# Window attention of a hybrid layer: one unit per group of heads, or one per tile of tokens

### What does this kernel compute?

```python
# 1024 tokens in 8 blocks of 128; 8 query heads of 64 in 2 groups of 4, one key and value head per group
k2, v2 = with_prev(k), with_prev(v)                      # a block sees itself and the block before it
s = einsum("bnqkgd,bnskd->bnkgqs", q, k2) * (HEAD_DIM ** -0.5)
s = where(mask, s + bias, -inf)
p = softmax(concatenate([s, sink], -1), -1)[..., :-1]
o = einsum("bnkgqs,bnskd->bnqkgd", p, v2)

proj = u @ w_in                                          # (1024 x 1024) @ (1024 x 2312)
xbc = silu(conv(xbc, conv_w, conv_b))                    # four taps along the tokens, 1024 channels
```

### What was edited?

The score matmuls of both groups of a tile are issued one after the other in turn, group 0 on the rows 0 to 63 and group 1 on the rows 64 to 127, and so are the matmuls of probabilities and values, on the columns 0 to 63 and 64 to 127. The second group gets a place of its own for its turned probabilities, in a part of `zg` that is written only later. The order of work on PE, ACT and DVE goes by tiles instead of units: scores of the tile, one half of the projection, the heads of the tile before, three quarters of the second half, both groups' transposes of the probabilities, and the rest of the second half. The number of matmuls, of their columns and of all other operations stays.

```diff
@@ -245,8 +245,8 @@
         u_hi, raw, w_lo, w_hi = ahead.u_hi, ahead.in_raw, ahead.in_lo, ahead.in_hi
         raw_out, wo_lo, wo_hi = ahead.out_raw, ahead.out_lo, ahead.out_hi
-        ext, sc, pT, bias, bias_rows, kT, v = brief(nc, 
-            ("conv_in", [P, CW - 1 + SEQ], F32), ("scores", [P, 2, 4, 2 * P], F32), ("probs_t", [P, 2, 4, P], F32),
+        ext, sc, pT0, bias, bias_rows, kT, v = brief(nc, 
+            ("conv_in", [P, CW - 1 + SEQ], F32), ("scores", [P, 2, 4, 2 * P], F32), ("probs_t", [P, 2, 4 * P], F32),
             ("win_bias", [P, 8, 2 * P], F32), ("bias_rows_sb", [8, 3 * P], F32), ("kT", [P, P + SEQ], F32),
             ("v_tok", [P, 1 + NT, P], F32))
         decay = sb("decay", [P, 2, SH, P])
@@ -270,6 +270,10 @@
         c4 = lambda ap: ap.rearrange("p (c n) -> p c n", c=4)
         hd = lambda ap: ap.rearrange("p (h d) -> p h d", h=SH)
         of_tile = lambda ap, t: ap[:, SH * t:SH * t + SH]
+
+        def pT(g, half_):
+
+            return pT0[:, half_, :] if g == 0 else zg[:, NT - 2 + half_, :]
         def p_bank(p):
             return ps[5 + p % 3]
@@ -453,8 +457,9 @@
             def probs_out(u):
                 act.wait_ge(s["pT_ps"], u + 1)
-                act.wait_ge(s["oT"], u)
-                act.activation(pT[:, 0, :, :], c4(ps[2 * (u % 2)][:, :]), ACT.Copy).then_inc(s["pT0"], 1)
+                if u >= 2:
+                    act.wait_ge(s["oT"], u // 2 * 2)
+                act.activation(pT(u % 2, 0), ps[2 * (u % 2)][:, :], ACT.Copy).then_inc(s["pT0"], 1)
             def heads_out(t):
                 act.wait_ge(s["oT"], 2 * t + 2)
@@ -521,30 +526,28 @@
                 if p == 12:
                     act.wait_ge(s["w1p"], 1)
                     act.activation(lnw, w1p, ACT.Ln).then_inc(s["lnw"], 1)
-            for u in range(UNITS):
-                if u >= 3 and u % 2 == 1:
-                    heads_out((u - 3) // 2)
-                if u:
-                    half_out(X_AT + u - 1)
-                if u % 2 == 1:
-                    i = place(("x", 3)) + u // 2
-                    if i < place(("z", 3)):
-                        rounded(i)
-                exps(u)
-                if u == 1:
+            for t in range(NT):
+                if t:
+                    half_out(X_AT + 2 * t - 1)
+                exps(2 * t)
+                half_out(X_AT + 2 * t)
+                exps(2 * t + 1)
+                if t:
+                    heads_out(t - 1)
+                else:
                     act.wait_ge(s["te_in"], 1)
                     act.activation(ea, ps[4][:, 0:NT * SH], ACT.Exp).then_inc(s["dts"], 1)
                     act.activation(cd, ps[4][:, NT * SH:2 * NT * SH], ACT.Exp).then_inc(s["dts"], 1)
                     act.activation(te, te, ACT.Exp).then_inc(s["dts"], 1)
-                if u:
-                    probs_out(u - 1)
+                probs_out(2 * t)
+                probs_out(2 * t + 1)
+                i = place(("x", 3)) + t
+                if i < place(("z", 3)):
+                    rounded(i)
             half_out(X_AT + UNITS - 1)
             rounded(place(("z", 3)))
-            for c in range(NC_ - 2):
+            for c in range(NC_):
                 silu(c)
-            probs_out(UNITS - 1)
-            silu(NC_ - 2)
-            silu(NC_ - 1)
             heads_out(NT - 1)
             for f in range(6):
                 gate_in(f)
@@ -599,9 +602,10 @@
                     i = place(piece)
                     pe.wait_ge(s["lo"], i + 1)
                     out, st = p_bank(p)[:, :], lambda k: [w[i % RING][:, P * k:P * k + P] for w in (w_hi, w_lo)]
-                for k in range(KD):
+                for k in ks:
                     m = product(out, st(k), [u[:, k, cols] for u in (u_hi, u_lo)], k == 0, k == KD - 1)
-                m.then_inc(s["p"], 1)
+                if KD - 1 in ks:
+                    m.then_inc(s["p"], 1)
 
             def gate_products(f, ks):
                 p = Z_AT + f
@@ -638,20 +642,21 @@
                 pe.matmul(ps[4][:, 0:NT * SH], upper[:, :], av, start=True, stop=True)
                 pe.matmul(ps[4][:, NT * SH:2 * NT * SH], ones[:, :], av, start=True, stop=True).then_inc(s["acs_ps"], 1)
-            def scores(u):
-                t, g = u // 2, u % 2
-                if u == 0:
+            def scores(t):
+
+                if t == 0:
                     pe.wait_ge(s["cleared"], 7)
                     pe.wait_ge(s["p_out"], half_at(("q", 3), 0) + 1)
-                if t == NT // 2 and g == 0:
+                else:
+                    pe.wait_ge(s["pT0"], 2 * t)
+                    pe.wait_ge(s["pT1"], 2 * t)
+                if t == NT // 2:
                     pe.wait_ge(s["p_out"], half_at(("q", 3), 1) + 1)
-                if u >= 2:
-                    pe.wait_ge(s["pT0"], u - 1)
-                    pe.wait_ge(s["pT1"], u - 1)
                 for j in range(4):
-                    m = pe.matmul(ps[2 * g + j // 2][:, 256 * (j % 2):256 * (j % 2) + 256], qT[64 * g:64 * g + 64, j, P * t:P * t + P],
-                                  kT[64 * g:64 * g + 64, P * t:P * t + 2 * P], start=True, stop=True)
-                m.then_inc(s["scores"], 1)
+                    for g in range(2):
+                        m = pe.matmul(ps[2 * g + j // 2][:, 256 * (j % 2):256 * (j % 2) + 256], qT[64 * g:64 * g + 64, j, P * t:P * t + P],
+                                      kT[64 * g:64 * g + 64, P * t:P * t + 2 * P], start=True, stop=True)
+                m.then_inc(s["scores"], 2)
             def prob_transposes(u):
                 g = u % 2
@@ -661,18 +666,19 @@
                         m = pe.transpose(ps[2 * g + half_][:, P * j:P * j + P], sc[:, g, j, P * half_:P * half_ + P], ident[:, :])
                 m.then_inc(s["pT_ps"], 1)
-            def heads(u):
-                t, g = u // 2, u % 2
-                pe.wait_ge(s["pT0"], u + 1)
-                pe.wait_ge(s["pT1"], u + 1)
-                if u == 0:
+            def heads(t):
+
+                pe.wait_ge(s["pT0"], 2 * t + 2)
+                pe.wait_ge(s["pT1"], 2 * t + 2)
+                if t == 0:
                     pe.wait_ge(s["dts"], 3)
-                elif g == 0:
+                else:
                     pe.wait_ge(s["oT_out"], t)
                 for half_ in range(2):
-                    m = pe.matmul(ps[4][64 * g:64 * g + 64, :], v[:, t + half_, 64 * g:64 * g + 64],
-                                  pT[:, half_, :, :].rearrange("p c n -> p (c n)"), start=half_ == 0, stop=half_ == 1)
-                m.then_inc(s["oT"], 1)
+                    for g in range(2):
+                        m = pe.matmul(ps[4][64 * g:64 * g + 64, :], v[:, t + half_, 64 * g:64 * g + 64], pT(g, half_),
+                                      start=half_ == 0, stop=half_ == 1)
+                m.then_inc(s["oT"], 2)
             def chunk(t):
@@ -769,22 +775,22 @@
                     value_transposes(p - 9)
                 if p == 11:
                     step_transposes()
-            for u in range(UNITS):
-                scores(u)
-                if u >= 2:
-                    heads(u - 2)
-                half(X_AT + u)
-                if u == 0:
+            for t in range(NT):
+                scores(t)
+                half(X_AT + 2 * t)
+                if t:
+                    heads(t - 1)
+                else:
                     step_sums()
-                else:
-                    prob_transposes(u - 1)
-            heads(UNITS - 2)
+                half(X_AT + 2 * t + 1, range(6))
+                prob_transposes(2 * t)
+                prob_transposes(2 * t + 1)
+                half(X_AT + 2 * t + 1, range(6, KD))
             for f in range(3):
                 gate_products(f, range(6))
-            prob_transposes(UNITS - 1)
+            heads(NT - 1)
             for f in range(3):
                 gate_products(f, range(6, KD))
-            heads(UNITS - 1)
             for f in range(3, 6):
                 gate_products(f, range(KD))
             chunk(0)
@@ -858,7 +864,7 @@
             def scores_in(u):
                 t, g = u // 2, u % 2
                 hs = slice(4 * g, 4 * g + 4)
-                dve.wait_ge(s["scores"], u + 1)
+                dve.wait_ge(s["scores"], 2 * t + 2)
                 if u >= 2:
                     dve.wait_ge(s["pT_ps"], u - 1)
                 for n in range(2):
@@ -890,9 +896,9 @@
             def probs_out(u):
                 dve.wait_ge(s["pT_ps"], u + 1)
-                if u:
-                    dve.wait_ge(s["oT"], u)
-                dve.tensor_copy(pT[:, 1, :, :], c4(ps[2 * (u % 2) + 1][:, :])).then_inc(s["pT1"], 1)
+                if u >= 2:
+                    dve.wait_ge(s["oT"], u // 2 * 2)
+                dve.tensor_copy(pT(u % 2, 1), ps[2 * (u % 2) + 1][:, :]).then_inc(s["pT1"], 1)
             def taps(i):
@@ -1016,22 +1022,23 @@
             rest_of(8)
             steps_out()
             dve.wait_ge(s["bias"], 16)
```

(30 more changed lines are left out.)

### What does the profiler show before the change?

The page is one execution under the profiler, slowest core; times in us unless marked ns, Lnnn a source line. Parts: engine busy times, 40 slices in busy tenths (PEclk is TensorE's granted clock), DMA queues, the critical chain, the costliest instruction groups (busy, mean ns, idle before and its releaser), DMA issues.

```text
span 2373.0 us, 31885 instructions
## 1 busy us (share of the span) xinstructions
PE 2213.0 (93%) x9978; PEld 1718.5 (72%) x9979; DVE 1639.5 (69%) x1874; ACT 1255.4 (53%) x1609; POOL 520.4 (22%) x521
## 2 busy tenths in 40 slices
PE   4899997996998599999999999999999999999997
PEld 3666666875787477777777777777777777777773
DVE  3147643763356668788698778789887777776676
ACT  3133343223233357577577666677775666665564
POOL 1000001431013512142043223123321412231122
PEclk8999998997999699999999999999999999999996
DMA  4401004005152479799799989799997978896676
GB/s 120 80 27 27 18 32 142 1 1 151 43 191 79 174 233 375 244 350 379 237 363 371 325 288 348 249 382 368 371 377 261 328 248 309 297 345 223 223 251 213
DMA packets 256552, 536.50 MB, mean 226 GB/s; under 512 B 36492, under 2 KB 56144, under 8 KB 256495
## 3 DMA queue, kind: packets, MB, share of 16 engines
q1 hardware_dynamic: 228322, 490.58, 58.0%
q0 software_dynamic: 21040, 44.63, 8.1%
q10 hardware_dynamic: 7133, 0.54, 0.3%
HBM read 502.84 MB, written 43.14 MB: 230 GB/s over the span
## 4 chain that ended last, share of the span: by engine, by line
PE 64%; issue 3%; DVE 3%; ACT 3%; DMA 1%; ACTq 1%; POOL 0%; DVEq 0%; SPq 0%; POOLq 0%
PE ex_h L1970 11%; PE ex_h L1969 11%; PE ex_h L1968 11%; PE ex_y L1968 4%; PE ex_y L1969 4%; PE ex_y L1970 4%; PE ex_h L1974 3%; PE ex_h L1975 3%; ACT w_rounded L2106 2%; PE ex_h L2023 2%; PE ex_y L1974 2%; PE ex_y L1975 2%; PE cx_b L1371 1%; PE cx_b L1372 1%; PE cx_b L1373 1%
## 5 line engine op out<-in xcount | busy, mean ns | idle before, releaser
L2203 DVE TENSOR_TENSOR w_rest<-raw_piece,w_rounded 128x2048 fp32r<-128x2048 f32 x413 | 928.1, 2287 | 157.9 <-ACT w_rounded L2106 148.6
L2106 ACT ACTIVATE w_rounded<-raw_piece 128x2048 fp32r<-128x2048 f32 x413 | 771.0, 1917 | 22.7 <-issue 17.6
L1968 PE MATMUL ex_h<-w_rounded,uT 128*128 128x512 f32 x1088 | 437.4, 402 | 2.3 <-issue 2.3
L1969 PE MATMUL ex_h<-w_rest,uT 128*128 128x512 f32 x1088 | 429.3, 395 | 0.0
L1970 PE MATMUL ex_h<-w_rounded,uT 128*128 128x512 f32 x1088 | 429.2, 395 | 0.0
L1915 POOL TENSOR_TENSOR spare<-spare 128x1 f32<-128x1 f32 x69 | 63.8, 925 | 904.8 <-DVE y_rows L2281 510.9
L1968 PEld LDWEIGHTS ex_h<-w_rounded,uT 128*128 128x128 f32 x1088 | 205.5, 189 | 47.6 <-issue 2.8
L1970 PEld LDWEIGHTS ex_h<-w_rounded,uT 128*128 128x128 f32 x1088 | 205.2, 189 | 45.0
L1969 PEld LDWEIGHTS ex_h<-w_rest,uT 128*128 128x128 f32 x1088 | 205.2, 189 | 44.9
L1968 PE MATMUL ex_y<-w_rounded,actT 128*128 128x512 f32 x544 | 226.1, 416 | 9.9 <-DVE actT L2238 9.9
L1969 PE MATMUL ex_y<-w_rest,actT 128*128 128x512 f32 x544 | 214.8, 395 | 0.0
(11 more groups left out here) (356 smaller groups left out, 3534.9 us busy)
## 6 DMA issues: line engine op xcount, KB each, us to landing
raw_piece<-in_w SPq DMA_DIRECT2D x414, 1024.0 KB, 9.7
w_in_raw<-in_w_in SPq DMA_DIRECT2D x14, 512.0 KB, 3.7
h_dram<-h_rows SPq DMA_DIRECT2D x10, 512.0 KB, 2.7
moe_rows_dram<-moe_rows SPq DMA_DIRECT2D x8, 512.0 KB, 2.6
h_tile<-h_dram SPq DMA_DIRECT2D x8, 512.0 KB, 6.7
out_rows<-h_tile SPq DMA_DIRECT2D x8, 512.0 KB, 2.6
x_rows<-in_x SPq DMA_DIRECT2D x3, 1024.0 KB, 9.5
w_in_raw<-in_w_in SPq DMA_DIRECT2D x8, 256.0 KB, 7.8
```

The lines of the kernel that those rows point to most:

```text
L1968: pe.matmul(ps, lhsT[0], rhs[0], start=start, stop=False)
L1969: pe.matmul(ps, lhsT[0], rhs[1], start=False, stop=False)
L2106: act.activation(w_hi[place_ % AHEAD][:, :], raw[place_][:, :], ACT.Copy).then_inc(s["hi"], 1)
L2203: dve.tensor_tensor(w_lo[q][:, :], raw[q][:, :], w_hi[q % AHEAD][:, :].bitcast(F32), ALU.subtract).then_inc(s["lo"], 1)
```

### How fast was the old version?

| | before |
|---|---|
| time, median of 3 runs | 2370.82 us (2369.18 to 2372.51) |
| the profiled execution: its own time, its span | 2374.66 us, 2373.0 us |
| PE busy over the span | 2213.0 us, 93% |
| DVE busy over the span | 1639.5 us, 69% |
| ACT busy over the span | 1255.4 us, 53% |
| stretch 137 to 321 us: PE, DVE, ACT busy of 184.0 us | 167.70, 123.78, 59.62 us |
| the same stretch: granted PE clock, share of full speed | 0.94 |
| two stretches of 23 us in it, from 206 and from 229 us: PE busy; clock | 21.00 us, 1.00; 21.01 us, 0.93 |

### Did it help?

Run time went down by 1.5%.

The changed kernel took 2336.09 us (median of 4 runs, 2331.34 to 2337.66) against 2370.0 us before (median of 4 runs as well): 34 us less, a ratio of 0.9849 with a 95% interval of 0.9835 to 0.9862. The profiled execution was the fastest of the four, 2331.34 us with a span of 2329.7 us.

What follows compares the result with a forecast made beforehand. PE with short waits was the limit before; with both overlaps, a DVE and ACT loop: 8 x 19.3 = 154 us, 36 us less. Between that and 28 us for one overlap, it took 32 us: 2339 us, range 2328 to 2356.

Steps and rivals of the forecast that it cites:

- two overlaps: Attention tiles: scores and heads of both groups each run side by side on the array; 36 us less than now.
- pairs on the two halves of the array run at the same time: Scores and heads on PE: a tile pays each once, 17.2 us of PE against 21.1 before.
- the loop through DVE and ACT, not PE, sets the pace once both overlap: Attention tiles: score intake, taps, exponentials, normalising, transposes, copy and weight piece make about 19 us a tile.
- the forecast 154 us: Attention stage with both overlaps: 8 tiles of 19.3 us, 36 us less than before.
- The named link: ACT's order: group 1's exponentials stand behind the next half's accumulator, which leaves only after DVE's taps, at about 8.7 us.
- the mixed case: Only the scores overlap: PE has 19.1 us, a tile takes about 20.3, 28 us saved in all.
- what the order gives alone: Neither scores nor heads overlap: PE's 21.1 us a tile and short waits leave a saving of 16 us.
- the saving reaches the end: After the attention stage: what follows waits for PE, so the saving should reach the kernel's end.
- The slower outcome: No overlap, scores wait for both groups' copies: 25 us a tile, about 2380 us; chance of slower 0.02.

### Why the prediction held, and which steps of it missed

The kernel was predicted at 2339 us, within 2328 to 2356, and took 2336.1 us; 32 us were forecast and 34 measured. That the two numbers are so near is in part luck: 32 us stood between the 36 us that the prediction had for two overlaps and the 28 us for one; both overlaps came, and the medians show 34.

The main cause of the gain is the order by tiles, which took away PE's waits for DVE's copies of the turned probabilities; the matmuls side by side are the smaller part. With the changed order but both groups' matmuls kept apart by full-array matmuls, so that none ran beside another, the kernel took 2350.2 us against 2371.4 us before: 21 of some 35 us (35 and not 34, as the kernel before took 1.4 us more beside this run). Letting them run in pairs brought the other 14 us. In the stretch of the attention, from its first score matmul to the first matmul of the scan, the same split reads 230.0, 204.9 and 192.6 us. It counts the order first and the pairs on top of it. Pairs without the order by tiles can't be had in this kernel, and the order was not parted from the second place for turned probabilities that it needs.

The order's part has two sides in the profile: PE stood idle 18.6 us of that stretch before and 0.8 us with the new order and no pairs, and its granted clock, a mean of spells at 2.4 and at 1.2 GHz, rose from 0.96 to 1.00. In the kernel before, PE waited 1.12 us ahead of the scores at 232.9 us; the scores took their usual 1.96 us, and the heads' matmuls (probabilities times values) behind them 3.29 us in place of 1.93; from 232.9 to 244.0 us the granted clock was 0.85. With the new order and no pairs the whole stretch had the full clock. The page "TensorE: Matmul & The Clock Gate" of the Trainium skill, in Part 1, has the clock set by how busy PE was shortly before; the trace agrees, with 0.96 where PE stood idle 18.6 us of the stretch and 1.00 where it stood idle 0.8. Once the matmuls run in pairs, PE is idle again, 16.0 us of 192.6, since it is now done before DVE and ACT are.

- The step that pairs on the two halves of the array run at the same time held. Sixteen score records take 2.00 us where eight took 1.96, and the heads' matmuls of both groups start 0.01 us apart. The Trainium skill, "TensorEngine Tiling (Array Packing)", under Key Properties, says that different tiles can load weights and multiply in parallel, and this trace agrees: matmuls ran in pairs on halves of the rows and of the columns, and the weight loads of the heads too started in pairs (the first at 220.17 us for both groups).
- The step that the loop through DVE and ACT, not PE, sets the pace once both overlap held: about 19.3 us a tile were estimated and 19.84 measured in the middle of the stretch. The terms of the estimate add up to 18.9 us and were taken as 19.3 without a reason given; the term left out is DVE's wait of 0.89 us a tile for ACT's rounding of a weight piece, and 18.9 + 0.89 is the 19.8 measured. That eight tiles still came near the forecast 154 us (seven took 135.7 us, 19.4 each) is luck: the first tile has no heads of an earlier one and took 15.8 us. The named link, exponentials of the second group behind a half that has to wait for the taps, was tested: with the two swapped on ACT a tile took 18.43 us, PE waited 0.94 us of it in place of 2.34, and the kernel took 2328.6 us.
- The step on the mixed case failed. The prediction put a tile at 20.3 us, and the gain at 28 us, if only the scores overlap. With the scores in pairs and the heads parted a tile took 19.83 us and the kernel 2335.1 us, the full gain: PE's 1.93 us of added work went into its idle time, which fell from 2.34 to 0.51 us a tile. The fault was to add short waits to PE's sum (19.1 + 1.2) in a case in which another loop, of 19.3 us by the prediction's own count, already ran longer than PE; a tile takes the longer of the two, not PE's work plus a margin.
- The size of what the order gives alone was too small: 16 us were forecast with no overlap at all, and 21 measured. The sum priced a tile at some 21.8 us, with short waits; with both groups parted it took 21.25 us with no wait, at full clock.
- The step that the saving reaches the end held: in the profiles the stretch of the attention is 37.4 us shorter, and the next one, the scan and the output projection, takes 154.7 us against 153.9; the medians show 34 us. With the exponentials moved ahead less of it arrived: 12.2 us in the stretch and 7.5 in the medians.
- The slower outcome, no overlap and 25 us a tile because the scores wait for the copies of both groups, did not come. With no pair at all a tile took 21.25 us, and the scores found the copies done: DVE's second copy ended at 220.72 us and the next scores began at 221.31, since a quarter of a half of the projection stands between the transposes and the scores.

Pairing took 1.99 + 1.93 = 3.9 us of PE's work out of a tile, some 31 us over eight tiles, and gave 14: the tile fell from 21.25 to 19.84 us only, where the loop through DVE and ACT became the limit.

### What carries over to other kernels?

Before matmuls are made to share the array, work out the loop through the other engines for the new order: a tile takes the longer of the two, and every microsecond that PE saves beyond that becomes idle time. Where a softmax runs beside independent matmuls, place enough of these between the scores and the transposes, and between the transposes and the next scores, that PE doesn't wait; here the new order was worth 21 us and the pairing 14. On an engine that works in order, put what others wait for (here the exponentials) ahead of what itself has to wait: that swap alone took another 7.5 us off the kernel.

### What did the hardware show that was not expected?

Matmuls on different parts of the array need not alternate in the program to run together. With two heads' matmuls of group 0 issued ahead of two of group 1, the first records of both groups still started 0.01 us apart, and the eight records took 1.94 us from the first start to the last end, against 1.93 with the groups in turns. With eight records of scores of one group ahead of eight of the other, the sixteen took 2.96 us, between 2.00 and 3.9. The Trainium skill, "TensorE: Matmul & The Clock Gate", under "What overlaps and what doesn't", has matmuls start and end strictly in the order of the program; the records of the heads in this run differ, and the measurement decides. An experiment that is to undo such an overlap has to put full-array work between the groups: three such matmuls were enough to part both pairs.

The same work further on also takes one of two lengths. From the end of the scan to the first matmul of the experts it was 281.2 to 281.3 us at a granted clock of 0.89 in three profiles: of the changed kernel, of that with the heads' matmuls issued group by group, and of that with the heads parted. It was 286.2 to 288.3 us at 0.87 or 0.88 in the other five: of the kernel before, of the kernels with both groups or the scores alone issued one after the other, of both groups parted, and of the exponentials ahead of the half. This fits the spread of 6 us among the runs of the changed kernel, and it makes the difference of the two profiled spans, 43.3 us, larger than that of the medians. What chooses between the two was not tested.
